# Two-layer decoder step on one core: six weight matmuls of a contraction step ordered product by product instead of piece by piece

**Trace summary.** One profiled execution on the slowest core, in us unless ns is written; L12 is line 12 of the kernel. 1 busy time (PEld: TensorE's weight loads), 2 busy tenths in 40 slices (PEclk: granted clock), 3 DMA queues, 4 the chain that ended last, 5 costly groups with the idle time before them and its releaser, 6 DMA issues. The chain is left out here.

```text
span 2745.0 us, 44639 instructions
## 1 busy us (share of the span) xinstructions
PE 2599.5 (95%) x18322; PEld 2456.3 (89%) x18322; DVE 927.2 (34%) x1558; ACT 767.5 (28%) x954; POOL 811.0 (30%) x206
## 2 busy tenths in 40 slices
PE   7999999898889999999999999999789799999997
PEld 6999999895579999999999999999455599999997
DVE  4211224686653211224321122311755432202234
ACT  4222223223223222224322222311444432212232
POOL 3333333221023333333333343432000033343332
PEclk9999999998789999999999999999876699999998
DMA  4222223310112222222222222234211022222122
GB/s 145 82 83 90 77 77 110 70 62 31 48 60 82 76 81 88 80 72 76 102 76 77 100 77 77 101 112 157 93 62 47 16 77 77 76 92 77 69 85 73
DMA packets 66902, 220.57 MB, mean 80 GB/s; under 512 B 14007, under 2 KB 31287, under 8 KB 51195
## 3 DMA queue, kind: packets, MB, share of 16 engines
q1 hardware_dynamic: 51280, 200.68, 21.2%
q10 hardware_dynamic: 15530, 18.63, 2.4%
HBM read 207.95 MB, written 11.33 MB: 80 GB/s over the span
## 5 line engine op out<-in xcount | busy, mean ns | idle before, releaser
L430 POOL TENSOR_TENSOR wl<-raw,wr 128x2048 fp32r<-128x2048 f32 (+2 forms) x200 | 807.3, 4036 | 1905.9 <-ACT wr L858 1905.9
L440 PE MATMUL ps<-xr,wr 128*128 128x256 f32 (+1 forms) x2432 | 727.3, 299 | 39.5 <-POOL wl L430 23.4
L442 PE MATMUL ps<-xr,wl 128*128 128x256 f32 (+1 forms) x2432 | 724.9, 298 | 0.0
L441 PE MATMUL ps<-xl,wr 128*128 128x256 f32 (+1 forms) x2432 | 724.9, 298 | 0.0
L440 PEld LDWEIGHTS ps<-xr,wr 128*128 128x128 f32 x2432 | 466.2, 192 | 43.5 <-issue 36.2
L440 PE MATMUL ps<-x2r,wr 128*128 128x256 f32 (+1 forms) x1664 | 491.8, 296 | 0.5 <-POOL wl L430 0.5
L442 PE MATMUL ps<-x2r,wl 128*128 128x256 f32 (+1 forms) x1664 | 490.0, 294 | 0.0
L441 PE MATMUL ps<-x2l,wr 128*128 128x256 f32 (+1 forms) x1664 | 489.9, 294 | 0.0
L441 PEld LDWEIGHTS ps<-xl,wr 128*128 128x128 f32 x2432 | 466.2, 192 | 0.2
L442 PEld LDWEIGHTS ps<-xr,wl 128*128 128x128 f32 x2432 | 465.7, 191 | 0.0
L858 ACT ACTIVATE wr<-raw 128x2048 fp32r<-128x2048 f32 (+1 forms) x200 | 351.6, 1758 | 369.6 <-PE ps L442 294.3
(11 more groups left out here) (312 smaller groups left out, 2027.8 us busy)
## 6 DMA issues: line engine op xcount, KB each, us to landing
raw<-in_up SPq DMA_DIRECT2D x88, 1024.0 KB, 4.8
raw<-in_down SPq DMA_DIRECT2D x32, 768.0 KB, 4.2
raw<-in_mixin SPq DMA_DIRECT2D x24, 1024.0 KB, 4.8
raw<-in_down SPq DMA_DIRECT2D x32, 640.0 KB, 3.9
raw<-in_ple SPq DMA_DIRECT2D x16, 640.0 KB, 3.9
raw<-in_mixout SPq DMA_DIRECT2D x8, 1024.0 KB, 4.9
kc<-in_kc SPq DMA_DIRECT2D x32, 256.0 KB, 3.5
vc<-in_vc SPq DMA_DIRECT2D x32, 256.0 KB, 3.5
```

The costliest lines, as they stand in the source:

```text
L430: e.tensor_tensor(wl[s][:, 0:p.width], raw[s][:, 0:p.width], wr[s][:, 0:p.width].bitcast(F32), ALU.subtract).then_inc(S(f"w_split{s}"), 1)
L440: e.matmul(out, wrt, xrt, start=first, stop=False)
L441: e.matmul(out, wrt, xlt, start=False, stop=False)
L442: return e.matmul(out, wlt, xrt, start=False, stop=last)
```

**Starting point.**

- time, median of 3 runs: 2738.8 us (2735.88 to 2739.21)
- the profiled execution: 2746.85 us, its span 2745.0 us
- mean granted TensorE clock: 0.947 of full speed
- PE (matmuls): 2599.5 us busy, 95% of the span, 18322 instructions
- PEld (weight loads): 2456.3 us busy, 89%, 18322 instructions
- DVE, ACT, POOL: 34%, 28%, 30% busy
- matmuls of line 440, the first of the three products: 2432 with xr, 1664 with x2r, 1408 with hr, 64 with pr: 5568
- DMA: 80 GB/s over the span

**Computes.**

```python
def swiglu(x, wi, wo):
    g, u = jnp.split(x @ wi, 2, axis=-1)
    return (jax.nn.silu(g) * u) @ wo
...
    for l in range(DEPTH):
        h = h + 0.5 * swiglu(rms_norm(h, W['ffn_norm1'][l]), W['ffn1_wi'][l], W['ffn1_wo'][l])
        hn = rms_norm(h, W['mix_norm'][l])
        if l % 2 == 0:
            mix, st = even_mixer(hn, even_states[l // 2], W, l // 2)
...
            mix, st = odd_mixer(hn, odd_past[l // 2], W, l // 2, l)
...
        h = h + mix
        h = h + 0.5 * swiglu(rms_norm(h, W['ffn_norm2'][l]), W['ffn2_wi'][l], W['ffn2_wo'][l])
        gate = jax.nn.sigmoid(rms_norm(h, W['ple_norm'][l]) @ W['ple_wg'][l])
        h = h + gate * (p[l] @ W['ple_wp'][l])
```

**Change tried.** In a contraction step the loop over the three products is now outside and the loop over the two column pieces inside. The six matmuls, their operands, and the order in which the three products are added to each piece stay the same. The weights of successive matmuls were wr, wr, wl, wr, wr, wl and are now wr, wr, wr, wr, wl, wl; the pieces were 256, 256, 256, 320, 320, 320 columns and now alternate, and with them the PSUM bank.

```diff
                             a, b = off + k * P, off + (k + 1) * P
                             r, q = rhs(tile, k)
-                            for hf in range(2):
-                                x0, x1 = (0, CUT) if hf == 0 else (CUT, T)
-                                mm = mm3(piece(u, hf), wr[s][:, a:b], wl[s][:, a:b],
-                                         r[:, x0:x1], q[:, x0:x1], k == 0, k == kn_ - 1)
+                            for n_, (w_, x_) in enumerate(((wr[s], r), (wr[s], q), (wl[s], r))):
+                                for hf, (x0, x1) in enumerate(((0, CUT), (CUT, T))):
+                                    mm = e.matmul(piece(u, hf), w_[:, a:b], x_[:, x0:x1],
+                                                  start=k == 0 and n_ == 0, stop=k == kn_ - 1 and n_ == 2)
                         off += kn_ * P
                         mm.then_inc(S("tile_done"), 1)
```

**Estimate beforehand.** The prediction took TensorE's matmul pace to bound the phases where the change acts; its one term, 2784 steps x 0 = 0 us, left the time at 2738.5 us, with a range of 2728 to 2749 us.

**Outcome.** Run time stayed within half a per cent, down by 0.45%.

The changed kernel takes 2731.15 us (median of 20 executions, 2717.29 to 2733.94), the kernel before 2739.49 us (20 executions, 2735.88 to 2742.67). The ratio of the two is 0.9955, with a 95% interval of 0.9944 to 0.9966: faster by 0.45%, or 12.4 us in the mean. The forecast was 2738.5 us and no difference that matters.

What follows compares the result with a forecast made beforehand.

Steps and rivals of the forecast that it cites:

- no change: Whole kernel: 2738.5 us expected, within 0.2% of the time before; chance 0.71.
- The bound and the count of instructions: Stretch 300 to 400 us: TensorE busy throughout, 746 matmuls 134 ns apart; no instruction removed or added, waits unmoved.
- The price of a step: Six matmuls of a contraction step: 3 x 0.12 + 3 x 0.15 = 0.81 us, as near 0.80 us as rounding allows.
- 2784 x 0 = 0 us: All 2784 steps from 5568 first products: distance follows the running matmul's width, not the piece change, so nothing is gained.
- way to faster: Weight reads disturb activation reads less: 1 ns less per matmul over 16704 gives 2722 us; faster by over 0.2%, chance 0.14.
- The stages that the change doesn't touch: Rest of the kernel: waits stand where they stood; the sum of the change counts only the 2784 steps, 0 us.
- the rivals: Slower: 2 ns on 4 more piece changes per step, 22 us, 2761 us, chance 0.15; faster: 2722 us, chance 0.14.

**Why the prediction of no change was wrong.**

Below, "old order" is the order of the six matmuls in the kernel before, piece by piece, and "new order" that of the kernel after.

**The bound and the count of instructions: right.** The forecast said that the pace of the matmuls sets the time of the projections, that no weight load would be saved and that no wait would move. There are 18322 matmuls and 18322 weight loads in both kernels, and the waits of TensorE in the projections are alike, but for the one collision that was in the profiled execution of the kernel before. That collision is one of a VectorE instruction with GpSimd's weight subtraction; with it made impossible the old order took 2740.19 us against 2739.33, ratio 0.9998.

**The price of a step: mis-sized.** The forecast read the starts of six matmuls in one stage, printed to 10 ns, and set the term to 2784 x 0 = 0 us. In that stage, with the split norm output xr as moving operand, it was right: 800.0 ns for six matmuls before and after, and 746 matmuls in 100 us in both. But over half the steps are in other stages. With x2r and hr the step fell from 793.3 to 790.0 ns, and in two stages with xr, 224 steps together, it rose from 793.3 to 800.0: 1536 x 3.3 - 224 x 6.7 = 3.6 us less in all. The forecast had named 1 ns less per matmul as its way to faster; measured were 3.3 / 6 = 0.55 ns, in 55% of the steps. That the alternation of the 256- and 320-column pieces does it was shown with the pieces alternated and the weights left in their old succession, which gave 790.0 and 800.0 ns in the same stages, but for one `down` phase at 780.0. What sets these steps is not settled. It is not the moving operand alone: in the kernel before, the steps with xr take 800.0 ns in the second `up` phase of the first feed-forward part and 793.3 in that of the third. It is not the order alone either: the output projection of the second mixer took 793.3 ns a step in five traces of the old order and 800.0 in a sixth, with 2.4 us of extra matmuls ahead. The Trainium skill, on the page "TensorE: Matmul & The Clock Gate", section "Back-to-back issue gap", gives 262 cycles for 256 columns at full clock, an estimated 109 ns, as the gap of isolated matmuls, in which the weight loads are left out. Here the distance was mostly 117 to 120 ns, so the measurement decides, and a part of 8 to 11 ns of each matmul is neither columns nor that gap.

**The stages that the change doesn't touch: the step that failed.** The forecast summed only the matmuls that the diff moves, and took the rest of the kernel as fixed. It isn't. The attention of the second layer comes in two lengths with the same 1095 matmuls: 258 to 259 us at a granted clock of 0.82, of which 92 to 95 us at 1.2 GHz (three traces), or 270 to 273 us at 0.72 to 0.74, with 141 to 151 us at 1.2 GHz (eight traces). TensorE is idle there again and again while it waits for VectorE and ScalarE, up to 3.1 us at a time, and its clock falls to 1.2 GHz after some of these waits and not after others. That a wait then falls elsewhere, and that one pattern or the other so goes on to the end, is my reading of the traces and not shown by itself. The share of executions with the short pattern changes with the moment at which the stage is reached. From the first matmul behind the first mixer to the last one ahead of the attention the old order needs 1127.3 to 1127.6 us and the new one 1125.0 to 1125.4 us. Of the old order 3 of 96 executions had a mean granted clock of 0.956 or more, of the new one 8 of 20. The three traces with the short attention are from such executions, the eight with the long one are not. To move only the arrival was enough to change the share: with 1.8 us of repeated matmuls ahead of the attention the old order had 4 of 7 such executions and took 0.9964 of the time before (0.9945 to 0.9983), and with 2.2 us of them the new order had 1 of 11 and 0.9987. The Trainium skill, in Part 1 of the page "TensorE: Matmul & The Clock Gate", calls the watch that TensorE's clock gate keeps on activity "free-running — it doesn't reset when your kernel starts". The traces agree as far as they go: the first rise to full clock came between 3.2 and 6.2 us after the first matmul in the eleven traces of this study.

The moment of arrival does not decide alone. In each trace the changes of the clock fall on one regular grid of times, to within 6 ns. Counted from the last place of that grid, the three short attentions began after 0.28, 0.30 and 1.07 us. Of the eight long ones six began after 1.58 us or more, but two after 0.67 and 0.75, between the short ones. What else decides stays open.

**The sum, as measured.** Over all executions of both kernels the means are 2738.6 and 2727.2 us, 11.4 us apart (12.4 against the 20 executions timed with the change). The executions with a granted clock of 0.956 or more, 2720.5 us in the mean, became more frequent; that gives an estimated (8/20 - 3/96) x (2731.7 - 2720.5) = 0.37 x 11.2 = 4.1 us. The others fell from 2739.1 to 2731.7 us, 7.4 us less, of which the steps explain 3.6. Of the remaining 3.8 us, 2.0 went back when 2.2 us of extra matmuls gave the new order the old arrival (2735.9 - 2.2 = 2733.7 against 2731.7), so by this estimate they hang on the arrival too. The last 1.8 us were not traced to a stage. One candidate is the first mixer, which took 134.0 to 141.9 us in the traces of the old order and 137.6 to 140.6 in those of the new one, with the same instructions and a granted clock of 0.66 to 0.73. The main cause of the measured outcome is thus the arrival at the attention against its clock, an estimated 6 of 11.4 us, ahead of the pace of the matmuls with 3.6. By the pace alone the kernel would have stayed within the 0.2% that the forecast called no change.

**What looked like the cause and wasn't.** In the profiled execution of the kernel before, VectorE's tensor_scalar on the gate rows began 0.08 us after GpSimd's weight subtraction and took 4.88 us in place of 0.50, then another 4.71 in place of 0.47; TensorE waited 8.0 us for it, in place of 1.5, and the stage was 9.6 us longer. Taking the collision away left the time of the old order where it was (0.9998, interval 0.9987 to 1.0010); forcing it in the new order raised the mean of the executions without a high clock by 6.8 us. It is real where it happens, but as a cause of the gain it is excluded: with it made impossible in the new order too, the ratio to the kernel before was 0.9953. A single pair of traces, 28 us apart, would have named it as the reason.

**The range.** 2728 to 2749 us held the median of 2731.15 but stood on the wrong middle; 0.14 was too little for "faster by over 0.2%", since the way of a small shift through a stage with two lengths was not among the rivals.

**What to carry to other kernels.**

A stage in which TensorE is idle often, with a granted clock well under 1.00 in its row, can have more than one length, and a shift of 1 to 2 us far ahead of it can move the kernel by more than the shift itself. Read the granted clock of the stages that a change doesn't touch, widen the range by what they can give, and look at the spread of the executions, not at one trace. Here two such stages varied, by 13 and by 8 us. The pace of matmuls should be read in every kind of stage, by counts over a long window: 746 in 100 us stood still here while 2498 in 330 us became 2509.

**What the runs showed of the hardware.**

- A tensor_scalar of VectorE from SBUF to SBUF that started 0.02 to 0.10 us after GpSimd's tensor_tensor of 128 x 2048 elements (4.5 to 4.7 us) ended only 0.3 us after that one had ended: it took 4.88, 4.71 and 4.90 us in place of about 0.5. A tensor_tensor with both inputs in SBUF ended 0.6 us after it (5.05 us in place of 0.74). The Trainium skill, page "Advanced Engine Details and Errata", section "VectorE Performance Modes", says that the second SBUF port of VectorE is shared with GpSimd, and that GpSimd's instructions and those of VectorE in a mode with two ports block each other. The traces agree for the tensor_scalar as far as the waiting goes; in which mode it ran they don't show. A tensor_scalar that had begun 0.21 us ahead of the subtraction took its 0.50 us.
- Matmuls at full clock keep exact steps, 800.0, 793.3, 790.0 and in one stage 780.0 ns for six matmuls of 256 and 320 columns. They depend on the order of the column pieces and on the stage, and not only on the moving operand: xr gave 800.0 in one stage and 793.3 in another of the same kernel.
- A stage in which TensorE's clock falls and rises can take several lengths with the same instructions: the attention 258 to 259 or 270 to 273 us, the first mixer 134.0 to 141.9 us.
- At half clock the distance from start to start was 213 ns for 256 columns and 267 ns for 320, the columns at 1.2 GHz and nothing else; at full clock it was mostly 117 to 120 and 145 to 149 ns, 10 to 16 ns above the columns at 2.4 GHz.
